# Six probability buffers and a five-unit lead in a long sparse-attention loop, and the pool weights scaled on another engine

**Profile.** How to read it: one execution, slowest core, us unless ns; L and a number is a source line. 1 busy time by engine, 2 the same in 40 slices (tenths; PEclk the granted TensorE clock), 3 DMA queues, 4 the chain that set the end, 5 groups by cost and what they waited for, 6 DMA issues and landing times.

```text
span 1670.3 us, 21796 instructions
## 1 busy us (share of the span) xinstructions
PE 1606.8 (96%) x8397; PEld 1341.1 (80%) x8397; DVE 1042.3 (62%) x1370; ACT 758.7 (45%) x949; POOL 106.1 (6%) x153
## 2 busy tenths in 40 slices
PE   7989999999999999999988999999989999999997
PEld 7878888888889888889975787888777977678886
DVE  5486756677765577755667465454566766775444
ACT  5434445454444443444368445444443455454332
POOL 1110002000100000001000021000000030200000
PEclk9999999999999999999989999999999999999999
DMA  9587764287765587763350345655655431555450
GB/s 341 198 275 261 245 211 141 91 292 248 265 238 172 168 290 253 244 219 119 106 177 1 114 139 170 200 188 186 183 203 200 153 129 51 202 196 193 178 201 26
DMA packets 209705, 311.83 MB, mean 187 GB/s; under 512 B 16553, under 2 KB 144581, under 8 KB 209376
## 3 DMA queue, kind: packets, MB, share of 16 engines
q1 hardware_dynamic: 203344, 287.86, 50.9%
q0 software_dynamic: 6288, 22.99, 3.8%
HBM read 306.59 MB, written 4.21 MB: 186 GB/s over the span
## 4 chain that ended last, share of the span: by engine, by line
PE 84%; DVE 7%; ACT 4%; DMA 2%; issue 1%; PEld 1%; POOL 0%; DVEq 0%; PEldq 0%; ACTq 0%; SPq 0%; POOLq 0%
PE ps L2338 25%; PE ps L2340 25%; PE ps L2339 25%; DVE wlo L1480 2%; ACT whi L817 1%; PE ps L2535 1%; PE ps L2399 1%; DMA raw<-in_ada_w 1%; PE ps L2677 1%; DMA area<-in_gate_b 1%; ACT xn L1169 1%; PE ps L2654 1%; PE ps L2829 1%; PE ps L2387 1%; PE ps L2758 0%
## 5 line engine op out<-in xcount | busy, mean ns | idle before, releaser
L1480 DVE TENSOR_TENSOR wlo<-raw,whi 128x2048 fp32r<-128x2048 f32 x246 | 559.8, 2292 | 213.5 <-ACT whi L817 213.0
L817 ACT ACTIVATE whi<-raw 128x2048 fp32r<-128x2048 f32 x250 | 472.8, 1910 | 169.5 <-PE ps L2340 144.3
L2338 PE MATMUL ps<-wlo,aT_hi 128*128 128x512 f32 (+1 forms) x1280 | 501.4, 392 | 5.2 <-DVE aT_lo L1513 1.8
L2340 PE MATMUL ps<-whi,aT_hi 128*128 128x512 f32 (+1 forms) x1280 | 493.3, 385 | 0.0
L2339 PE MATMUL ps<-whi,aT_lo 128*128 128x512 f32 (+1 forms) x1280 | 492.6, 385 | 0.0
L2338 PEld LDWEIGHTS ps<-wlo,aT_hi 128*128 128x128 f32 x1280 | 240.7, 188 | 55.0 <-issue 8.3
L2340 PEld LDWEIGHTS ps<-whi,aT_hi 128*128 128x128 f32 x1280 | 240.4, 188 | 48.8
L2339 PEld LDWEIGHTS ps<-whi,aT_lo 128*128 128x128 f32 x1280 | 240.9, 188 | 45.7 <-issue 0.5
L2338 PE MATMUL ps<-wlo,hT_hi 128*128 128x512 f32 (+1 forms) x496 | 193.2, 389 | 4.8 <-DVE wlo L1480 4.8
L2340 PE MATMUL ps<-whi,hT_hi 128*128 128x512 f32 (+1 forms) x496 | 192.0, 387 | 0.0
L2339 PE MATMUL ps<-whi,hT_lo 128*128 128x512 f32 (+1 forms) x496 | 191.8, 387 | 0.0
(11 more groups left out here) (348 smaller groups left out, 1273.7 us busy)
## 6 DMA issues: line engine op xcount, KB each, us to landing
raw<-in_ffn_w_in SPq DMA_DIRECT2D x176, 512.0 KB, 4.9
raw<-in_ffn_w_out SPq DMA_DIRECT2D x88, 512.0 KB, 4.3
raw<-in_w_ff SPq DMA_DIRECT2D x64, 512.0 KB, 4.6
raw<-in_ada_w SPq DMA_DIRECT2D x48, 512.0 KB, 5.4
raw<-in_w_in SPq DMA_DIRECT2D x48, 512.0 KB, 4.5
raw<-in_xattn_w_kv SPq DMA_DIRECT2D x32, 512.0 KB, 7.2
raw<-in_xattn_w_q SPq DMA_DIRECT2D x16, 512.0 KB, 4.8
raw<-in_xattn_w_o SPq DMA_DIRECT2D x16, 512.0 KB, 4.6
```

Of the source, the lines that this page charges most:

```text
L817: act.activation(to, of, ACT.Copy).then_inc(hi_ready[slot], 1)
L1480: dve.tensor_tensor(lo, of, hi, ALU.subtract).then_inc(lo_ready[slot], 1)
L2338: pe.matmul(o, lh, rl, start=start, stop=False, skip_group_check=True)
L2340: return pe.matmul(o, lh, rh, start=False, stop=stop, skip_group_check=True)
```

**Old kernel.**

- median of 3 runs: 1676.34 us (1672.52 to 1678.62)
- the profiled execution: 1672.04 us, span of its profile 1670.3 us
- mean granted clock of TensorE: 0.991
- busy: TensorE, VectorE, ScalarE, GpSimd: 96%, 62%, 45%, 6%
- first feed-forward, from its first product to the next stage: 64 to 254 us
- long attention: 859 to 929 us

**Computes.**

```python
p = jnp.stack(groups, axis=2)                      # window means minus the token, four groups
y = jnp.einsum('bsgc,gcd->bsgd', p, w).reshape(B, S, D) + b
return y * scale
```

```python
p_cmp = softmax(where(vis, q @ k_cmp.T, NEG)) * any(vis)    # 15 compressed blocks
o_cmp = p_cmp @ v_cmp
o_slc = softmax(where(pos <= t, q @ k_sel.T, NEG)) @ v_sel  # here: all blocks are selected
o_win = softmax(where(wmask, q @ k_win.T, NEG)) @ v_win     # window of 512: here all earlier tokens
return g0 * o_cmp + g1 * o_slc + g2 * o_win
```

**Patch.** In the first feed-forward, the transfer of the pool weights is issued by GpSimd after the fourth conditioning sum's store, and the multiplications of bias and weights by the scale are done by VectorE, after slot 1's low part in rounds 5 (bias and one half) and 6 (the other half).

In the long attention there are six probability buffers; the two new ones lie where the parts of the hidden rows are kept in the feed-forwards. The lead of `nsa_top` and `exps` is five units, that of the scores three pairs; one pair is scored before the products of zeros. GpSimd scales the window branch's columns, VectorE the selected branch's; `turn` waits for GpSimd's half between the two. `keep_cmp` is on VectorE, after the first unit of the next group. `out_hi` and `out_lo` stand one unit later than before (u % 4 = 2 and 3).

```diff
--- before.py
+++ after.py
@@ -118,6 +118,8 @@
         aT_hi = sb("aT_hi", [P, KD, S], F32R)
         aT_lo = sb("aT_lo", [P, KD, S], F32R)
         hs = sb("hs", [P, T, 512])
+        with nc.sbuf_tensor("more_probs", [P, 1024], F32) as more_probs:
+            pass
         hT_hi = sb("hT_hi", [P, 4, S], F32R)
         hT_lo = sb("hT_lo", [P, 4, S], F32R)
         gain = sb("gain", [P, 2, D])
@@ -126,7 +128,7 @@
             pass
         area = sb("area", [P, 14000])
         zero = sb("zero", [P, 512], F32R)
-        small = sb("small", [P, 70])
+        small = sb("small", [P, 106])
         ps = ctx.enter_context(nc.psum_tensor("ps", [P, 8, 512], F32))
 
         ident = cst[:, C_IDENT:C_IDENT + 128]
@@ -159,6 +161,7 @@
         gate_half, silu_made, hid_made = sem("gate_half"), sem("silu_made"), sem("hid_made")
         hid_turned, hT_hi_made, hT_made = sem("hid_turned"), sem("hT_hi_made"), sem("hT_made")
         scored, maxed, exped, weighed = sem("scored"), sem("maxed"), sem("exped"), sem("weighed")
+        inverted, window_weighed = sem("inverted"), sem("window_weighed")
         probs_turned, probs_kept, pv_done = sem("probs_turned"), sem("probs_kept"), sem("pv_done")
         o_hi, o_kept = sem("o_hi"), sem("o_kept")
         cmp_scored, cmp_centred, cmp_exped, cmp_weighed = (sem(f"cmp_{n}") for n in ("scored", "centred", "exped", "weighed"))
@@ -191,6 +194,9 @@
         xnf = xn[:, :, :].rearrange("p t n -> p (t n)")
         hsf = hs[:, :, :].rearrange("p t n -> p (t n)")
         Pb = [xnf[:, 512 * b:512 * b + 512] for b in range(4)]
+        nsa_P = Pb + [more_probs[:, 512 * b:512 * b + 512] for b in range(2)]
+        AHEAD = len(nsa_P)
+        nmx6, den6, rec6 = small[:, 70:82], small[:, 82:94], small[:, 94:106]
         nmx4, den4, rec4 = small[:, 26:34], small[:, 34:42], small[:, 42:50]
         cross_P = [xnf[:, 256 * b:256 * b + 256] for b in range(4)]
         cross_bank = (2, 3, 6, 7)
@@ -597,6 +603,9 @@
                     n = ada_sums.next() - 1
                     pool.wait_ge(ada_used, n + 1)
                     pool.dma_start(ada_dram[n // 2][:, 256 * (n % 2):256 * (n % 2) + 256], ada_acc(m, n)).then_inc(ada_out[n % 4], 16)
+                    if i == 3 and m == 1:
+                        pool.dma_start(pool_raw.rearrange("p (k n) -> p k n", n=256),
+                                       A["pool_w"][0].rearrange("g (k p) n -> p (g k) n", p=P)).then_inc(pool_in, 16)
                     if i == 5:
                         then()
                 for b in range(4):
@@ -657,14 +666,6 @@
                         pool.dma_start(pool_b, A["pool_b"][0].unsqueeze(0).to_broadcast([P, D])).then_inc(mix_in, 16)
                         pool.dma_start(pool_s, A["pool_scale"][0].unsqueeze(0).to_broadcast([P, D])).then_inc(mix_in, 16)
                         pool.dma_start(area[:, 8192:8192 + 4 * 384], A["constants"][:, C_BAND:C_END]).then_inc(mix_in, 16)
-                        pool.dma_start(pool_raw.rearrange("p (k n) -> p k n", n=256),
-                                       A["pool_w"][0].rearrange("g (k p) n -> p (g k) n", p=P)).then_inc(pool_in, 16)
-                        pool.wait_ge(mix_in, 48)
-                        pool.tensor_tensor(pool_b, pool_b, pool_s, ALU.mult).then_inc(pool_b_made, 1)
-                        pool.wait_ge(pool_in, 16)
-                        for k in range(2):
-                            w = pool_raw.rearrange("p (g k n) -> p g k n", g=4, k=2)[:, :, k, :]
-                            pool.tensor_tensor(w, w, pool_s.rearrange("p (g n) -> p g n", g=4), ALU.mult).then_inc(pool_scaled, 1)
                     if self.norms == 5:
                         load_mem()
                     if ada_sums.n < 3 * ada_each:
@@ -717,6 +718,13 @@
 
                 def nsa_attend(self):
                     enter()
+                    for u in range(32):
+                        t, b = u // 4 % 2, 2 * (u % AHEAD)
+                        w, h = P * (t + 1), 4 * (u // 8) + u % 4
+                        pool.wait_ge(inverted, u + 1)
+                        p = nsa_P[u % AHEAD][:, w:2 * w]
+                        pool.tensor_scalar(p, p, rec6[:, b + 1:b + 2], gates[:, t, 3 * h + 2:3 * h + 3],
+                                           ALU.mult, ALU.mult).then_inc(window_weighed, 1)
 
                 def head(self):
                     stages.next()
@@ -1162,12 +1170,12 @@
                     enter()
 
                     def exps(u):
-                        U, t, b = units.n + u, u // 4 % 2, 2 * (u % 4)
-                        w = P * (t + 1)
+                        U, t, b = units.n + u, u // 4 % 2, 2 * (u % AHEAD)
+                        w, probs = P * (t + 1), nsa_P[u % AHEAD]
                         act.wait_ge(maxed, U + 1)
                         for j, (c, n) in enumerate(((0, w), (w, w))):
-                            last = act.activation(Pb[u % 4][:, c:c + n], Pb[u % 4][:, c:c + n], ACT.Exp, scale=-1.0,
-                                                  bias=nmx4[:, b + j:b + j + 1], accum_out=den4[:, b + j:b + j + 1])
+                            last = act.activation(probs[:, c:c + n], probs[:, c:c + n], ACT.Exp, scale=-1.0,
+                                                  bias=nmx6[:, b + j:b + j + 1], accum_out=den6[:, b + j:b + j + 1])
                         last.then_inc(exped, 1)
 
                     def keep(u):
@@ -1184,25 +1192,17 @@
                         act.activation(aT_hi[:, 2 * g:2 * g + 2, t * P:(t + 1) * P],
                                        ps[:, 7, 0:256].rearrange("p (j q) -> p j q", j=2), ACT.Copy).then_inc(o_hi, 1)
 
-                    def keep_cmp(gi):
-                        act.wait_ge(cmp_turned, gi + 1)
-                        if gi >= 2:
-                            act.wait_ge(pv_done, groups.n + gi - 1)
-                        act.activation(nsaPc[gi % 2][0:N_CMP], ps[0:N_CMP, 6, :].rearrange("p (r q) -> p r q", r=4), ACT.Copy)\
-                           .then_inc(cmp_kept, 1)
-
-                    exps(0)
-                    exps(1)
-                    exps(2)
+                    for u in range(5):
+                        exps(u)
+                    keep(0)
+                    exps(5)
                     act.wait_ge(cmp_centred, 1)
                     act.activation(cmpP, cmpP, ACT.Exp).then_inc(cmp_exped, 1)
-                    for u in range(32):
+                    for u in range(1, 32):
                         keep(u)
-                        if u + 3 < 32:
-                            exps(u + 3)
-                        if u % 4 == 2:
-                            keep_cmp(u // 4)
-                        if u % 4 == 1 and u > 4:
+                        if u + 5 < 32:
+                            exps(u + 5)
+                        if u % 4 == 2 and u > 4:
                             out_hi(u // 4 - 1)
                     out_hi(7)
                     units.next(32)
@@ -1671,6 +1671,13 @@
                                 split(0, ub[0] + i + 1)
                                 first_half(i)
                             split(1, ub[1] + i + 1)
+                            if mixing and i == 5:
+                                dve.wait_ge(mix_in, 48)
+                                dve.tensor_tensor(pool_b, pool_b, pool_s, ALU.mult).then_inc(pool_b_made, 1)
+                            if mixing and i in (5, 6):
+                                dve.wait_ge(pool_in, 16)
+                                w = pool_raw.rearrange("p (g k n) -> p g k n", g=4, k=2)[:, :, i - 5, :]
+                                dve.tensor_tensor(w, w, pool_s.rearrange("p (g n) -> p g n", g=4), ALU.mult).then_inc(pool_scaled, 1)
                             ada_rows(self.norms, n, range(3))
                             second_half(i)
                             split(2, ub[2] + i + 1)
@@ -1930,15 +1937,15 @@
 
                 def nsa_top(self, u):
 
-                    U, t, b = units.n + u, u // 4 % 2, 2 * (u % 4)
+                    U, t, b = units.n + u, u // 4 % 2, 2 * (u % AHEAD)
                     w = P * (t + 1)
                     dve.wait_ge(scored, U + 1)
-                    if u >= 4:
-                        dve.wait_ge(probs_turned, U - 3)
+                    if u >= AHEAD:
+                        dve.wait_ge(probs_turned, U - AHEAD + 1)
                     for j in range(2):
-                        last = dve.tensor_tensor_reduce(Pb[u % 4][:, w * j:w * j + w], ps[:, u % 4, w * j:w * j + w],
+                        last = dve.tensor_tensor_reduce(nsa_P[u % AHEAD][:, w * j:w * j + w], ps[:, u % 4, w * j:w * j + w],
                                                         cst[:, C_CAUSAL + S - w:C_CAUSAL + S], -1.0, BIG, ALU.add, ALU.min,
-                                                        nmx4[:, b + j:b + j + 1])
+                                                        nmx6[:, b + j:b + j + 1])
                     last.then_inc(maxed, 1)
 
```

(46 more changed lines are left out.)

**After the run.** The edit cost 0.52% of the run time.

The changed kernel takes 1681.38 us (median of 14 runs, 1679.35 to 1686.54), the kernel before, run beside it, 1672.49 us (14 runs). The ratio is 1.0052 (95% interval 1.0042 to 1.0062), so it is slower by 8.7 us (7.0 to 10.4). The profiled execution has a span of 1680.6 us at a mean granted clock of 0.986; that of before 1670.3 us at 0.991.

The account below looks back on a forecast made before the run. TensorE, busy for 96% of the span, was taken as the bound, with other engines counting where it waits. -6.5 and +8.1 gave +1.6 on 1676.3, so 1678 us; range 1663 to 1686 (8 in 10), the forecast's own 1673 to 1683.

Parts of the forecast that it names:

- Part two: Long attention: all its edits together cost +8.1 us, between +5 and +10.
- Part one: First feed-forward: moving the pool weights' transfer and multiplications removes TensorE's 4.75 us stop and 1.8 us of clock, -6.5 us.
- Rival 4: First feed-forward: part one does nothing since the slab is late anyway; total +8, 1684.5 us; chance 0.09.
- The ring: Long attention: the cycle of waits between engines stays and its period goes from 14.08 to 16.7 us, +2.6.
- B: Long attention, from the reciprocal after long values to the next, short values: 2.91 us against 3.11 before.
- C: Long attention, from the end of short values to the next reciprocal: 3.75 us against 2.18 before.
- D: Long attention, from the reciprocal after short values to the next, long values: 2.88 us against 2.40 before.
- A: Long attention, from the end of long values to the next reciprocal: 3.11 us against 2.34 before.
- Rivals 1 and 2: Long attention: 1, depth pays, total -14, 1662 us, chance 0.14; 2, period stays 14 us, total -5, 1671, chance 0.14.
- GpSimd's half: Long attention: GpSimd's scaling of the window columns takes 0.4 us for 128 columns and 0.6 for 256.
- hold-up of 0.33: Long attention: VectorE's own half, 0.33 us, delays GpSimd's scaling because the two engines hold each other up.
- The clock: Rival 3, long attention: the granted clock falls to its lower level, +20 us over three periods, total +22, 1698; chance 0.07.

Follow-up runs that it names:

- alone: The changed kernel with part one undone, so only the attention's edits against the kernel before: 1689.09 us, ratio 1.0100.
- With the clock held: Zeros in the loop: the changed kernel plus five products of zeros before every second pair of scores; 1676.39 us, ratio to before 1.0020.
- the earlier taking: The changed kernel with the values' result taken one unit earlier, as in the kernel before: 1668.56 us, ratio to before 0.9974.
- The zeros at the start: Zero products in TensorE's first attention stop: eight added to the fastest kernel, 1659.07 us; fourteen added to the one with zeros in the loop, 1675.60 us.
- the fastest kernel: The changed kernel with the values' result taken earlier, low part before the maximum, copy on ScalarE, exponential first: 1662.29 us, ratio to before 0.9936.

**Why the prediction was right, and where it was off.**

The time was put at 1678, and it is 1681.4 beside a before of 1672.5 (1676.3 in the three runs shown first): +8.7 us where +1.6 was worked out. It lies in the range of 1663 to 1686 and in the forecast's own of 1673 to 1683. The ratio of 1.0052 is at the edge of the 0.5% that was named as no change.

That the number came so close is partly luck. The forecast hung on the median of three runs, and fourteen runs put that kernel 3.9 us lower. From 1672.5 the same sum gives 1674.1, 7.3 us under what was measured; its own range, moved along, would end at 1679 and miss it, and the wide one would hold it by 0.8 us. Part two was said to lie between +5 and +10 us, and alone it is +16.7 (13.7 to 19.7).

- **Part one: right.** -6.5 worked out, -6.3 to -6.5 in the trace; slab at 80.6 (79.8), no stop of TensorE, no window under 1.00 behind it in that stage. The low part was ready at 84.8 (84.1), 0.5 us before its first use at 85.38, not 1.2. Rival 4 falls.
- **The ring: right.** B 2.89 (2.91), C 3.77 (3.75), D 2.82 (2.88), short values 1.59; A is 2.48 from the turn on at 889.18 to the reciprocal at 891.66, and the 2.47 of the prediction is its 3.11 less the scores' 0.64. The rest of A's 3.59 is the scores, 1.11 us at the low clock where 0.64 was put; ahead of A the long values take 3.62 instead of 2.46. With the clock held, the period is 16.66 for 16.7. Of the signs, VectorE's idle before it takes the values is 1.04 and 0.78 us (some 1.3 was named), and before a maximum 3.57 and 2.20 (some 2). Rivals 1 and 2 fall. (Rival 1 put TensorE's own work in a period at 11.1 us; the rows below have it busy for 12.30, so even an ideal order would not have reached 11.1.) That the later taking is what carries it was in the terms A and C (+0.77 and +1.57 of +2.6); the earlier taking gives 14.09, so it is the whole of it.
- **GpSimd's half: right in sum, with errors that cancel.** 0.52 and 0.69 us instead of 0.4 and 0.6 (whose floor, 0.26, was a mean with one row of 2.07 us in it; half of those rows take 0.19 or less), and 0.67 instead of 0.58 for the copy, but no hold-up of 0.33: GpSimd starts 0.06 us after VectorE, 893.44 against 893.38. The rule weighed in the prediction (Trainium skill, "SBUF — State Buffer", section "Who interferes with whom") would have one of the two wait for the other, if VectorE's runs in a two-port mode. VectorE's half takes 346 and 418 ns beside GpSimd and 343 and 410 ns without it, so it doesn't wait; whether GpSimd's 0.52 holds a wait can't be told, since no run has it alone.
- **The clock: the mis-sized term.** It was given 0.07 and +20 us, against it a window of before at 1.00 and a longest stop of 1.5 us. The stops of the ring were as worked out (1.40 at most; the one of 2.04 us ahead of the seventh values was not in the sum), and the clock fell anyway, for part of each period: 18.28 and 19.61 instead of 16.7 us. From the first values to the seventh it was 57.69 us (874.03 to 931.72) against 42.23, +15.5 where +7.9 was worked out, and +6.7 with the zeros. So by the profiles with and without zeros the low clock cost 8.8 us in the three periods on which this rival put +20, and 2.4 us behind them (+1.9 against -0.5). The medians with and without zeros differ by 5.0 only, because the zeros take 2.4 us at the start and because of falls elsewhere such as the one at 1456 us. Without those 2.4 us the attention with zeros is 8.3 us longer than before, where 8.1 was worked out: the clock is what the sum left out. The step that failed is the argument against this rival: it took the length of the longest stop, and one window of before. A period of before and one of the changed kernel, as windows:

```profile
884.48:898.56 14.08, 12.30 (x98) 7.55 (x97) 11.38 (x59) 11.92 (x45) 0.00 (x0) 1.00 0.00 1
```
```profile
884.45:902.73 18.28, 14.27 (x98) 8.51 (x97) 10.22 (x53) 11.20 (x42) 4.85 (x8) 0.91 0.00 0
```

TensorE stands still for 1.7 us of the first (stops of 0.22, 0.88 and 0.60 us) and for 4.0 us of the second (1.40, 0.75, 0.69 and 1.17 us), with 1.9 us where the zeros fill it. The prediction compared 11.1 us of work in 14.08 and in 16.7 and didn't count the stops; what exactly decides the clock is not shown.
- **The end and the start: small errors.** From the seventh values to the projection: 10.22 against 8.32 us, +1.9 where -1.1 was put; with the zeros -0.5. The start, from 848.96 to the first values at 874.03: +2.1 where +1.3 was put; the stop is 1.25 us longer than before (3.54 against 2.29), and behind it the clock is at 0.50 from 870 to 875 us. The zeros at the start show that this low clock is worth some 3 us in the fastest kernel (3.2 by the medians); in the kernel with zeros in the loop they bring the first values 2.0 us forward.

Sum of the profiled execution: -6.3, +2.1, +15.5 and +1.9 make +13.1 before rounding; with +0.1 elsewhere and less the 2.9 us of chance at 1350 us it is +10.3.

**A better version.** The kernel with the part one edit, six buffers, GpSimd's half, the high part in time and the low part ahead of the maximum, the copy on ScalarE, the exponential first and the eight products of zeros takes 1659.07 us: 0.9914 of before (0.9901 to 0.9927), 22.3 us under the changed kernel.

**What to carry to other kernels.**

In a loop with several engines, write down the ring of waits before giving it more buffers: here the buffers and GpSimd's half together were worth 0.8 us a period, 0.44 of it GpSimd's half, and taking a result one unit later cost 2.6, because more work then stood in front of it on both engines. Whatever lengthens the ring makes TensorE idle more, so price the clock with it: add up all the stops of a period and not only the longest, look at the same windows in the changed kernel, then try a few products of zeros that keep the engine busy and change nothing else. And compare profiles by markers along the span rather than by the spans alone, since a chance fall of the clock elsewhere, here 3 us, can hide or feign a difference.

**What the runs showed of the hardware.**

- The granted clock fell to the lower level for part of each period (0.66 at 885 to 890 us, 0.55 at 905 to 910) in a loop in which TensorE stopped for 1.40, 0.75, 0.69 and 1.17 us in a period of 18.28. With stops of 0.22, 0.88 and 0.60 us in 14.08 it stayed at 1.00, and so it did with 0.23, 0.75 and 0.90 us in 16.66, when five products of zeros stood in each half of the period. Where zeros filled a stop of 1.95 or 3.54 us at the start, 870 to 875 us read 1.00 instead of 0.50.
- It isn't fully repeatable: one program has 0.50 at 1348 to 1352 us in one execution and 1.00 in the next, worth 2.9 us; after stops of 2.04 and 2.05 us in the same place of two kernels it fell in one and not in the other.
- A tensor_scalar on GpSimd takes 0.52 us for 128 x 128 and 0.69 us for 128 x 256 numbers, VectorE 0.35 and 0.41 for the same. VectorE's takes no longer beside GpSimd's than without it; GpSimd's was never seen alone.
- A multiplication of 128 x 1024 numbers by as many takes VectorE 1.22 us and GpSimd 2.39, the latter with VectorE at work beside it.
